# A down projection by column halves, 16 of 44 pairs of feature blocks with seven block products for eight

### Which function is being tuned?

```python
h = rms_norm(x, ln_ffn_pre[l])
u = causal_depthwise_conv(h @ w_ffn_up[l], ffn_conv_w[l], ffn_conv_b[l])
gate, up = jnp.split(u, [FFN_HIDDEN], axis=-1)
f = (jax.nn.gelu(gate, approximate=True) * up) @ w_ffn_down[l]
x = x + rms_norm(f, ln_ffn_post[l])
```

### What was edited?

The down projection now goes through one column half (1024 columns) after the other, in pairs of feature blocks: 22 pairs in each half, 44 in all, two tiles in each. In 8 pairs of each half, every second one, the two by two product (two row blocks, two feature blocks, two column blocks of 512) is made of seven products of 128 x 128 x 512 in place of eight, the Strassen-Winograd form. Its weight sums `t_raw` come from VectorE, their high part from ScalarE and their low part from VectorE; its row sums `s_raw` come from GpSimd. Four of the seven products gather over the whole half in the four PSUM banks that the other half's result doesn't hold at that time, and `fold` adds them to the result's banks once in each half, between the two row passes of `fold_products`. The high part of the activations moves from GpSimd to ScalarE. The first half's squares and gained rows are made while the second half runs. The loops over the steps are unrolled on all engines but SyncE. Some semaphores in earlier stages are merged, and `hT_high`/`hT_low` share their space with the new buffers. Lines that go are those of the kernel above; the core of what comes:

```diff
+PAIRS = FC // 2
+DOWN_PAIRS = 2 * PAIRS
+def seven(q):
+    half, at = q // PAIRS, q % PAIRS
+    return at % 2 == 1 and ((5, 3)[half] <= at <= (19, 17)[half])
+SEVENS = [q for q in range(DOWN_PAIRS) if seven(q)]
+EIGHTS = [q for q in range(DOWN_PAIRS) if not seven(q)]
+SEVENS_BY = [sum(q < (half + 1) * PAIRS for q in SEVENS) for half in range(2)]
+FOLD_AT = PAIRS - 2, 2 * PAIRS - 4
+FINAL_AT = 2 * PAIRS - 2
+def result_bank(half, t, k):
+    return 4 * t + 2 * half + k
+def sum_banks(half):
+    return [result_bank(1 - half, t, k) for t in range(TT) for k in range(2)]
...
+        s_high = [s_split[:, b, :, :] for b in range(2)]
+        s_low = [s_split[:, 2 + b, :, :] for b in range(2)]
+        s_raw = [hid32[:, b, :, :].rearrange("p c n -> p (c n)").rearrange("p (j n) -> p j n", n=P) for b in range(2)]
+        seven_high = [seven_split[:, b, :, :] for b in range(2)]
+        seven_low = [seven_split[:, 2 + b, :, :] for b in range(2)]
+        folds = [nx[:, t, 1024 + 512 * k:1536 + 512 * k] for t in range(TT) for k in range(2)]
...
+            for half in range(2):
+                with sp.Fori(0, FC // 4) as i:
+                    for j in range(4):
+                        load(T_DOWN + half * FC + j, rows_of[:, bass.ds(i, 1), j, half, :], (1, TILE), i, 4)
...
+            def triple(to, high, low, w_high_, w_low_, start):
+                nc.tensor.matmul(to, high, w_high_, start=start, stop=False, skip_group_check=True)
+                nc.tensor.matmul(to, high, w_low_, start=False, stop=False, skip_group_check=True)
+                return nc.tensor.matmul(to, low, w_high_, start=False, stop=True, skip_group_check=True)
+            def down_rows(q, e, t):
+                half, tile = q // PAIRS, T_DOWN + 2 * q + e
+                if e == 0:
+                    pe.wait_ge(ff["split"], q + 1)
+                ready(tile)
+                high, low = high_and_low(q)
+                rows = slice(t * P, (t + 1) * P)
                 for k in range(2):
...
                     w = slice(k * 512, (k + 1) * 512)
...
+                    last = triple(banks[result_bank(half, t, k)], high[:, e, rows], low[:, e, rows],
+                                  whi(tile)[:, w], wlo(tile)[:, w], q % PAIRS == 0 and e == 0)
                 return last
 
...
+            def eight_products(q):
+                for e in range(2):
+                    down_rows(q, e, 0)
+                    down_rows(q, e, 1).then_inc(tiles_used, 1)
+            def seven_products(q):
+                half, s, tile = q // PAIRS, SEVENS.index(q), T_DOWN + 2 * q
+                first = s in (0, SEVENS_BY[0])
+                high, low = high_and_low(q)
+                sums, mine = sum_banks(half), slice(0, 512)
+                b = s % 2
+                def result(t, k):
+                    return banks[result_bank(half, t, k)]
+                def with_t(to, j, a_high, a_low, start):
+                    return triple(to, a_high, a_low, t_high[:, j, :], t_low[:, j, :], start)
+                pe.wait_ge(ff["split"], q + 1)
+                ready(tile)
+                triple(banks[sums[0]], high[:, 0, 0:P], low[:, 0, 0:P], whi(tile)[:, mine], wlo(tile)[:, mine],
+                       first).then_inc(tiles_used, 1)
+                ready(tile + 1)
+                triple(result(0, 0), high[:, 1, 0:P], low[:, 1, 0:P], whi(tile + 1)[:, mine], wlo(tile + 1)[:, mine], False)
+                triple(result(0, 1), s_high[b][:, 3, :], s_low[b][:, 3, :], whi(tile + 1)[:, 512:], wlo(tile + 1)[:, 512:],
+                       False).then_inc(tiles_used, 1)
+                pe.wait_ge(ff["t_low"], 2 * s + 1)
+                with_t(banks[sums[1]], 0, s_high[b][:, 0, :], s_low[b][:, 0, :], first)
+                with_t(banks[sums[3]], 1, s_high[b][:, 2, :], s_low[b][:, 2, :], first)
+                pe.wait_ge(ff["t_low"], 2 * s + 2)
+                with_t(banks[sums[2]], 2, s_high[b][:, 1, :], s_low[b][:, 1, :], first)
+                with_t(result(1, 0), 3, high[:, 1, P:], low[:, 1, P:], False).then_inc(ff["sevens_done"], 1)
+            def fold_products(q, half):
+                for n in range(4):
+                    last = down_rows(q + n // 2, n % 2, 1)
                 last.then_inc(ff["first_rows"], 1)
...
+                pe.wait_ge(ff["folded"], 3 * half + 1)
+                for n in range(4):
+                    down_rows(q + n // 2, n % 2, 0).then_inc(tiles_used, 1)
+            def final_products(q):
+                for n in range(4):
+                    last = down_rows(q + n // 2, n % 2, 0)
+                last.then_inc(ff["first_rows"], 1)
+                pe.wait_ge(ff["folded"], 6)
+                for n in range(4):
+                    down_rows(q + n // 2, n % 2, 1).then_inc(tiles_used, 1)
+            for q in range(DOWN_PAIRS):
+                if q == SEVENS[0]:
+                    pe.wait_ge(ff["ups"], UP_GROUPS + 2)
+                if q == PAIRS:
+                    pe.wait_ge(ff["folded"], 3)
+                if q == SEVENS[SEVENS_BY[0]]:
+                    pe.wait_ge(ff["sq"], 4)
+                    pe.wait_ge(ff["scaled"], 4)
+                if seven(q):
+                    seven_products(q)
+                elif q in FOLD_AT:
+                    fold_products(q, FOLD_AT.index(q))
+                elif q == FINAL_AT:
+                    final_products(q)
+                elif q - 1 not in (*FOLD_AT, FINAL_AT):
+                    eight_products(q)
...
+            def down_high(n):
+                tile = T_DOWN + n
+                s = tile % SLOTS
+                act.wait_ge(raw_loaded[s], 16 * (tile // SLOTS + 1))
+                act.wait_ge(tiles_used, tile - SLOTS + 1)
+                width = 512 if n % 2 == 0 and seven(n // 2) else TILE
+                nc.scalar.copy(whi(tile)[:, 0:width], raw[s][:, 0:width]).then_inc(high_made, 1)
+            def pair_high(q):
+                if q < PAIRS:
+                    act.wait_ge(ff["hidden"], UP_GROUPS if seven(q) else q + 1)
+                if not seven(q):
+                    act.wait_ge(tiles_used, T_DOWN + 2 * EIGHTS[EIGHTS.index(q) - 2] + 2)
+                    nc.scalar.copy(high_and_low(q)[0], hidden_pair(q)).then_inc(ff["high"], 1)
+                    return
+                s = SEVENS.index(q)
+                wait(act, ff["sevens_done"], s - 1)
+                nc.scalar.copy(high_and_low(q)[0], hidden_pair(q))
+                act.wait_ge(ff["s_sums"], s + 1)
+                nc.scalar.copy(s_high[s % 2], s_raw[s % 2]).then_inc(ff["high"], 1)
+            def sums_high(s):
+                act.wait_ge(ff["t_sums"], s + 1)
+                wait(act, ff["sevens_done"], s)
+                for j in (0, 2):
+                    nc.scalar.copy(t_high[:, j:j + 2, :], t_raw[:, j:j + 2, :]).then_inc(ff["t_high"], 1)
...
+            def down_low(n):
+                tile = T_DOWN + n
+                s = tile % SLOTS
+                dve.wait_ge(high_made, tile + 1)
+                width = 512 if n % 2 == 0 and seven(n // 2) else TILE
+                v.tensor_tensor(wlo(tile)[:, 0:width], raw[s][:, 0:width], whi(tile)[:, 0:width].bitcast(F32),
+                                ALU.subtract).then_inc(low_made, 1)
+            def weight_sums(q):
+                tile = T_DOWN + 2 * q
+                wait(dve, ff["t_low"], 2 * SEVENS.index(q))
+                for n in range(2):
+                    dve.wait_ge(raw_loaded[(tile + n) % SLOTS], 16 * ((tile + n) // SLOTS + 1))
+                at = tile % SLOTS * TILE
+                b = raw_slots[:, at:at + 2 * TILE].rearrange("p (b n) -> p b n", n=512)
+                done(v.tensor_tensor(t_raw[:, 0:2, :], b[:, 1::2, :], b[:, 0:2, :], ALU.subtract))
+                done(v.tensor_tensor(t_raw[:, 2, :], b[:, 3, :], t_raw[:, 0, :], ALU.subtract))
+                v.tensor_tensor(t_raw[:, 3, :], b[:, 2, :], t_raw[:, 2, :], ALU.subtract).then_inc(ff["t_sums"], 1)
+            def sums_low(s):
+                for j in range(2):
+                    dve.wait_ge(ff["t_high"], 2 * s + j + 1)
+                    at = slice(2 * j, 2 * j + 2)
+                    v.tensor_tensor(t_low[:, at, :], t_raw[:, at, :], t_high[:, at, :].bitcast(F32),
+                                    ALU.subtract).then_inc(ff["t_low"], 1)
+            def fold(half):
+                p1, p5, p6, p7 = [banks[b] for b in sum_banks(half)]
+                c11, c12, c21, c22 = [banks[result_bank(half, t, k)] for t in range(TT) for k in range(2)]
+                u2, u4, u3, u5 = folds
+                dve.wait_ge(ff["sevens_done"], SEVENS_BY[half])
+                done(v.tensor_copy(u2, p1))
+                done(v.tensor_tensor(c11, c11, u2, ALU.add))
+                done(v.tensor_tensor(u2, u2, p6, ALU.add))
+                done(v.tensor_tensor(u4, u2, p5, ALU.add))
+                v.tensor_tensor(c12, c12, u4, ALU.add).then_inc(ff["folded"], 1)
+                done(v.tensor_tensor(u3, u2, p7, ALU.add))
```

(146 more changed lines are left out.)

96 lines of the change are left out of this document (31 added, 65 removed).

### What does the profiler show before the change?

The page is one execution under the profiler, slowest core; times in us unless marked ns, Lnnn a source line. Parts: engine busy times, 40 slices in busy tenths (PEclk is TensorE's granted clock), DMA queues, the critical chain, the costliest instruction groups (busy, mean ns, idle before and its releaser), DMA issues.

```text
span 1796.1 us, 34875 instructions
## 1 busy us (share of the span) xinstructions
PE 1776.5 (99%) x12968; PEld 1652.1 (92%) x12968; DVE 1146.8 (64%) x1845; ACT 909.1 (51%) x1372; POOL 152.6 (8%) x187
## 2 busy tenths in 40 slices
PE   8999999999999999999999999999999999999998
PEld 7999998899999789999999889999999999988886
DVE  7666665656777766776656566766666666644445
ACT  6666654554555555554445455454545454433333
POOL 0110110000110101000000000100000000133221
PEclk9999999999999999999999999999999999999999
DMA  9655555565444466666565646666666666565654
GB/s 314 181 153 160 147 163 183 176 190 178 150 153 141 153 199 176 179 205 176 171 176 181 195 140 189 197 189 194 195 217 192 197 195 198 189 196 190 196 192 137
DMA packets 236875, 327.99 MB, mean 183 GB/s; under 512 B 14584, under 2 KB 170416, under 8 KB 236288
## 3 DMA queue, kind: packets, MB, share of 16 engines
q1 hardware_dynamic: 235120, 320.23, 57.9%
q0 software_dynamic: 1680, 6.72, 1.2%
HBM read 324.79 MB, written 2.13 MB: 182 GB/s over the span
## 4 chain that ended last, share of the span: by engine, by line
PE 92%; DVE 2%; ACT 2%; issue 1%; DMA 1%; POOL 0%; SPq 0%; DVEq 0%; ACTq 0%; POOLq 0%
PE bank L554 16%; PE bank L555 16%; PE bank L556 16%; PE bank L562 8%; PE bank L563 7%; PE bank L564 7%; PE bank L1204 3%; PE bank L1203 3%; PE bank L1202 3%; PE bank L589 2%; PE scores L589 2%; PE bank L592 1%; PE scores L1204 1%; PE scores L1203 1%; PE scores L1202 1%
## 5 line engine op out<-in xcount | busy, mean ns | idle before, releaser
L1784 DVE TENSOR_TENSOR w_low<-raw,w_high 128x1024 fp32r<-128x1024 f32 x600 | 731.7, 1229 | 538.7 <-ACT w_high L1248 537.4
L1248 ACT CAST w_high<-raw 128x1024 fp32r<-128x1024 f32 x600 | 623.6, 1048 | 625.1 <-PE bank L556 316.0
L554 PE MATMUL bank<-hT_high,w_high 128*128 128x256 f32 x2592 | 724.0, 279 | 0.7 <-DVE hT_low L1792 0.3
L555 PE MATMUL bank<-hT_low,w_high 128*128 128x256 f32 x2592 | 717.9, 277 | 0.0
L556 PE MATMUL bank<-hT_high,w_low 128*128 128x256 f32 x2592 | 717.9, 277 | 0.0
L554 PEld LDWEIGHTS bank<-hT_high,w_high 128*128 128x128 f32 x2592 | 487.1, 188 | 7.7 <-issue 6.9
L556 PEld LDWEIGHTS bank<-hT_high,w_low 128*128 128x128 f32 x2592 | 486.8, 188 | 0.0
L555 PEld LDWEIGHTS bank<-hT_low,w_high 128*128 128x128 f32 x2592 | 486.6, 188 | 0.1
L562 PE MATMUL bank<-w_high,yT_high 128*128 128x512 f32 x384 | 152.1, 396 | 0.4 <-POOL yT_low L2641 0.4
L564 PE MATMUL bank<-w_high,yT_low 128*128 128x512 f32 x384 | 149.8, 390 | 0.0
L563 PE MATMUL bank<-w_low,yT_high 128*128 128x512 f32 x384 | 149.7, 390 | 0.0
(11 more groups left out here) (346 smaller groups left out, 2064.7 us busy)
## 6 DMA issues: line engine op xcount, KB each, us to landing
raw<-in_w_up SPq DMA_DIRECT2D x176, 512.0 KB, 4.5
raw<-in_w_in SPq DMA_DIRECT2D x88, 512.0 KB, 3.8
raw<-in_w_down SPq DMA_DIRECT2D x88, 512.0 KB, 4.6
raw<-in_w_swa SPq DMA_DIRECT2D x72, 512.0 KB, 4.1
raw<-in_w_c SPq DMA_DIRECT2D x47, 512.0 KB, 4.5
raw<-in_w_mlao SPq DMA_DIRECT2D x32, 512.0 KB, 4.0
raw<-in_w_swao SPq DMA_DIRECT2D x32, 512.0 KB, 4.6
raw<-in_w_out SPq DMA_DIRECT2D x32, 512.0 KB, 4.1
```

The lines of the kernel that those rows point to most:

```text
L554: nc.tensor.matmul(to, h, act_h[:, chunk, :], start=first, stop=False, skip_group_check=True)
L555: nc.tensor.matmul(to, h, act_l[:, chunk, :], start=False, stop=False, skip_group_check=True)
L1248: nc.scalar.copy(whi(tile, i, n), raw[s][:, :]).then_inc(high_made, 1)
L1784: v.tensor_tensor(wlo(tile, i, n), raw[s][:, :], whi(tile, i, n).bitcast(F32), ALU.subtract).then_inc(low_made, 1)
```

### What were the times without the change?

| | |
|---|---|
| median of 3 | 1797.12 us (1796.86 to 1798.66) |
| profiled execution: time, span | 1797.92 us, 1796.1 us |
| TensorE matmul busy | 1776.5 us, 99% |
| VectorE busy | 1146.8 us, 64% |
| ScalarE busy | 909.1 us, 51% |
| GpSimd busy | 152.6 us, 8% |
| granted TensorE clock, mean | 0.999 |

### Faster or slower?

Change in run time: +2.0%.

| | before | after |
|---|---|---|
| median | 1797.67 us (6 runs) | 1832.51 us (6 runs, 1831.74 to 1834.27) |
| ratio | | 1.0195, 95% interval 1.0184 to 1.0206 |
| profiled execution: time, span | 1797.92, 1796.1 us | 1831.84, 1830.0 us |
| TensorE matmul busy | 1776.5 us | 1781.2 us, 97% |
| VectorE busy | 1146.8 us | 1290.5 us, 71% |

The kernel became slower by 34.8 us. The page of the kernel after shows where: these are the busy tenths of its 40 slices of 45.75 us each. The down projection lies in the last seven, and of the first of these only in the last fifth.

The account below looks back on a forecast made before the run. TensorE was taken to bound the down projection: 1797.1 us, less 10.9 for matmuls saved, plus 2.9 for stalls (2.4 at the folds, 0.5 for small waits), gives 1789.1 us; predicted 1789 us, range 1786 to 1795.

Parts of the forecast that it names:

- The matmuls saved: Down projection on TensorE: sixteen pairs with 21 matmuls in place of 24 remove 48, at 0.227 us each 10.9 us.
- VectorE's own load: Down projection, one plain and one seven-product pair: low parts, weight sums and their low parts take VectorE about 9.5 us.
- All fit under 10.2 us: Per two pairs, VectorE about 9.5, ScalarE about 7.5 and GpSimd about 9 us fit under TensorE's 45 matmuls, 10.2 us.
- The way to slower: Down projection: VectorE and GpSimd, near 90% busy, stretch each other some 15%; round about 11.2 us, time about 1800; slower 0.08.
- GpSimd's low part: Down projection: three low parts on GpSimd at 2.10 us each in a plain and a seven-product pair.
- four sums of 128 columns: Down projection: four sums on GpSimd in a plain and a seven-product pair, at an estimated 0.6 us each.
- The lead of 5 us: Down projection: the other engines have a lead of some 5 us, as weights are split three tiles ahead.
- The fold places: At each of two folds the next pair's activations are cast late: about 1.2 us each, 2.4 us together.

### Why was the prediction wrong?

**Outcome and main cause.** The forecast was 1789 us, faster; the kernel took 1832.5 us against 1797.7 before. The main cause: VectorE's subtractions with two inputs in SBUF and GpSimd's reading operations take turns, so that VectorE's 9.0 us of work in each round (one plain pair and one with seven products) takes 12.9 us, and TensorE, which needs 10.2, waits. Sixteen rounds that are each 2.8 us short make 44.8 us; 39.7 us were lost in them, as a head start covered the rest, and another 6.5 at the two folds, where the gathered products are added to the result. With GpSimd's operations replaced by writes of a constant, all else kept, the kernel took 1786.9 us and TensorE waited 0.2 us in the stage in place of 46.3. With the same writes made three times each, so that GpSimd was busy for 7.0 us a round, more than the 5.7 us of its real work, it took 1789.6 us.

**The matmuls saved: right.** 48 matmuls at 0.227 us were to give 10.9 us. The stage's 1,008 matmuls need 228.5 us, and in the run in which GpSimd only wrote it took 228.7 us, against 239.5 before.

**VectorE's own load: right.** It was put at about 9.5 us a round; undisturbed it measured 8.9 to 9.1 us.

**"All fit under 10.2 us": the step that failed.** The prediction laid VectorE's 9.5, ScalarE's 7.5 and GpSimd's 9 us side by side and asked of each alone whether it fits. Two of the three are not independent: for the most part their times add up. VectorE's 512-column sum took 0.69 us in the open and 1.66 us beside a GpSimd low part. The Trainium skill says as much, on the page SBUF — State Buffer, section SBUF: two separate sides: the two engines share a pair of ports, by "an exclusive lock, not a bandwidth split", which a VectorE operation with two SBUF inputs needs against a GpSimd operation that reads SBUF; the one that starts first has it for the whole instruction. The trace agrees with the turns, and the run in which GpSimd wrote constants for 7.0 of 10.2 us agrees with the limit to reading operations: the sum stayed at 0.69 us. That VectorE needs two inputs for it no run here tried. On the extent the trace differs a little: the most that one of these VectorE subtractions lost in the stage was 1.1 us (1.78 us for 0.68, 2.32 for 1.21), where GpSimd's shortest operation of 512 columns takes 1.29.

**The way to slower: named, sized too small.** The prediction's strongest way to slower was that the two engines stretch each other's operations by some 15%, for a round of 11.2 us and 1800 us in all, with a chance of 0.08. The mechanism was the right one, the stretch was not: a round of 13.0 us is 44% over VectorE's 9.0. (15% on its own 9.5 us would have been 10.9, not 11.2.) Nothing in its rows gave the 15%. The kernel before held a warning, in the spread of GpSimd's low part:

```profile
L2745 POOL TENSOR_TENSOR hidden_low<-hidden_staged,hidden_high x22: 1288/2150/2155, 1132.2 to 1767.4; 128x512 fp32r<-128x512 f32 x22
```

The prediction took the mean of 2.10 us as this operation's own length, but its shortest is 1.29 us. (Its four sums of 128 columns, put at 0.6 us each by estimate, took 0.46 at the shortest.) The low part was 0.8 us longer beside a VectorE that was busy for less than half of the time, and the prediction's plan had VectorE busy for over 90%. VectorE's own row in this stage showed next to nothing, a mean of 1.25 us for 1.22 at the least. Two records of the kernel before tell why: a VectorE operation that started at 1609.36 us took 1.31, and GpSimd's low part, which started 0.3 us behind it, took 2.15. The one that came second paid. That VectorE would pay as much in its turn was not to be read from its row.

**The lead of 5 us: of little help.** A head start pays for one late spell, once. Here each round lacked 2.8 us, 22.4 us in each of the two stretches of eight rounds, and 20.3 and 19.4 us were lost: it paid for 2 to 3 us in each. The waits began in the first round of each stretch (5.9 and 5.8 us up to the plain pair behind it, matmuls at the lower clock included), and the fourth to the seventh round of the first stretch lost 2.8 us each.

**The fold places: right in kind, a half of the size.** At each fold TensorE goes through two pairs in two row passes, and the prediction had the next pair's activations come late there: 2.4 us in two places. With all pairs plain the kernel took 1802.2 us, 4.5 over before, with 2.5 and 2.3 us of waits at those places and 0.2 elsewhere. Each place waits twice, before the fold's second pair as well as behind the fold, and the prediction saw only the second. In the change itself the places cost 3.4 and 3.1 us.

**How much the load matters.** With VectorE's weight sums left out the kernel took 1807.6 us, with half as many seven-product pairs 1806.0 us. Both are far below 1832.5, as the turns of the two engines want, and both are above what VectorE's work plus what GpSimd holds it up gave (1796 and 1799 us). With the weight sums gone GpSimd was busy for 19.4 of 20.6 us for 11.4 us of work, and TensorE waited for its low parts. With only GpSimd's four row sums a round made as writes the kernel took 1818.8 us and a round 12.0 us: so the three low parts held VectorE up by 3.0 us a round and the row sums by 1.0. What share of the two misses is GpSimd's being held up and what is the burst within a round was not separated by a run.

### What carries over to other kernels?

When work is moved to idle engines, VectorE and GpSimd are to be budgeted together where VectorE's operations have two inputs in SBUF and GpSimd's read SBUF: add to each one's load what the other holds it up (here 4 us of GpSimd's 5.7 to VectorE's 9.0) before comparing it with the engine that sets the pace. In a profile the sign is a line whose durations are of two kinds, one near the minimum and one about a GpSimd operation above it; a mean well above the minimum in the kernel before is the warning. An arithmetic saving of 12.5% in 16 of 44 pairs was worth less than nothing here, as the work that it makes had to pass through such a pair of engines.

### What did the runs show of the hardware?

- A VectorE subtraction of 128 x 512 fp32 with two SBUF inputs took 0.691 us alone and 1.66 us beside a GpSimd subtraction of the same size, which itself takes 1.29 us alone and 1.3 to 2.3 us beside VectorE. One of 1024 columns took 1.21 us alone and up to 2.32.
- In the kernel before, where VectorE's operation had started first, it took 1.31 us and GpSimd's of 512 columns 2.15: the engine that came second paid.
- GpSimd writes of a constant held VectorE up in no measurable way: 0.691 to 0.693 us for the same sum with GpSimd busy for 7.0 of 10.2 us.
- 12.9 of 13.0 us "busy" on VectorE were 9.0 us of work; the time in which it is held up counts as busy in the profile.
- After a wait of 2.75 us the granted TensorE clock was still 1.00 for the first 1.3 us of matmuls and then 0.50 for 3.4 us; after the waits of 0.8 to 1.0 us in the later rounds it stayed at 1.00.
